# Hybrid trunk step with hierarchical mixture of experts: twelve expert weight buffers in two parities, first gather index on VectorE, final normalisation reordered

## The diff under test

The six raw buffers become twelve: six for even experts and six for odd ones (`mraw[x]`, x the parity), each with semaphores of its own, and a load for expert e now waits for the release by expert e - 2. The loops over experts are unrolled by two. All six units of expert 0 are loaded in the course of the last `w_o` block (before: two, the other four behind `res_done`), and those of expert 1 start once the last rows are in `vbuf`. The first two units of expert 0 are also copied by ScalarE inside the last `w_o` block. The index column of expert 0 is converted by VectorE straight behind the slot list (before: by GpSimd, which converts all the others as before). The matmuls that make the per-slot scales move from ahead of expert 0's gate and up matmuls to behind them, and VectorE's overflow lists from ahead of the experts to behind them. In the final normalisation the loads and stores are split in two column halves, and VectorE adds the left half of row tile q + 1 before it finishes tile q. Small tiles move to other places of the memory; a few semaphores are merged.

```diff
@@ -195,14 +196,20 @@
         a_w = a_h + Q * D * 4
         hT = at("hT", a_w, [P, 4, TN])
         g2b = at("g2b", a_w + 4 * TB, [P, D])
-        a_k = a_w + 4 * TB + D * 4
+        a_y = a_h + D * 4
+        a_k = a_y + 4 * UB
+        assert a_k >= a_w + 4 * TB + D * 4
         SQ1 = D * 3 // 4
         mjunk = work[:, 0:SQ1 // 2].bitcast(BF16)
 
 
         mraw_a = at("mraw_a", a_m, [P, 2, UNIT])
         mraw_b = at("mraw_b", 8 * UB, [P, 4, UNIT])
-        mraw = [mraw_a[:, x, :] for x in range(2)] + [mraw_b[:, x, :] for x in range(4)]
+        mraw_c = at("mraw_c", a_ct, [P, 2, UNIT])
+        mraw_d = at("mraw_d", a_y, [P, 4, UNIT])
+        assert a_ct + UB >= a_end
+        mraw = ([mraw_a[:, 0, :], mraw_a[:, 1, :], mraw_c[:, 0, :], mraw_c[:, 1, :], mraw_b[:, 0, :], mraw_b[:, 1, :]],
+                [mraw_b[:, 2, :], mraw_b[:, 3, :], mraw_d[:, 2, :], mraw_d[:, 3, :], mraw_d[:, 0, :], mraw_d[:, 1, :]])
         xg = at("xg", a_m + 2 * UB, [P, D])
...
@@ -510,37 +519,53 @@
                 sp.dma_start(raw[:, s, :].rearrange("p (k c) -> p k c", k=4),
                              w_o_v[:, 4 * kk:4 * kk + 4, nb * OW:(nb + 1) * OW]).then_inc(raw_in[s], 16)
 
-            def load_g(e, i):
+            def load_g(e, x, i):
 
                 src = (w_up_v if i % 2 else w_gate_v)[e][i // 2]
-                ge(sp, mlo, 4 * (e - 1) + i + 1)
-                sp.dma_start(mraw[i].rearrange("p (i m) -> p i m", i=2), src).then_inc(m_in[i], 16)
-
-            def load_d(e, k):
-                ge(sp, dn_done if k else dn_half, e)
-                sp.dma_start(mraw[4 + k], w_down_v[e][:, k, :]).then_inc(m_in[4 + k], 16)
+                ge(sp, mlo, 4 * (e - 2) + i + 1)
+                sp.dma_start(mraw[x][i].rearrange("p (i m) -> p i m", i=2), src).then_inc(m_in[x][i], 16)
+
+            def load_d(e, x, k):
+                ge(sp, dn_done if k else dn_half, e - 1)
+                sp.dma_start(mraw[x][4 + k], w_down_v[e][:, k, :]).then_inc(m_in[x][4 + k], 16)
 
             sp.wait_ge(ml_done, 4)
             for i in range(2):
-                load_g(0, i)
-            sp.wait_ge(res_done, NOB)
+                load_g(0, 0, i)
+            sp.wait_ge(y_done, KH)
+            load_g(0, 0, 2)
+            sp.wait_ge(gel_done, KH)
+            sp.wait_ge(out_in, 16 * 10)
+            load_g(0, 0, 3)
+            sp.wait_ge(unit_used, n_wo + NOB * NOU)
+            for k in range(2):
+                load_d(0, 0, k)
+            sp.wait_ge(htr, 4 * NOB)
+            sp.wait_ge(v_out, 16 * NOB)
+            for i in range(2):
+                load_g(1, 1, i)
             for i in range(2, 4):
-                load_g(0, i)
+                load_g(1, 1, i)
             for k in range(2):
-                load_d(0, k)
-            for e in range(1, 3):
-                for i in range(4):
-                    load_g(e, i)
-            with sp.Fori(2, NE - 1) as e:
-                for i in range(2):
-                    load_g(e + 1, i)
+                load_d(1, 1, k)
+            for i in range(4):
+                load_g(2, 0, i)
+
+            def pair(n):
+                for x in range(2):
+                    e = 2 * n + x
+                    for i in range(4):
+                        load_g(e + 1, 1 - x, i)
+                    for k in range(2):
+                        load_d(e, x, k)
+
+            with sp.Fori(1, NE // 2 - 1) as n:
+                pair(n)
+            for i in range(4):
+                load_g(NE - 1, 1, i)
+            for x in range(2):
                 for k in range(2):
-                    load_d(e - 1, k)
-                for i in range(2, 4):
-                    load_g(e + 1, i)
-            for e in range(NE - 2, NE):
-                for k in range(2):
-                    load_d(e, k)
+                    load_d(NE - 2 + x, x, k)
 
             sp.wait_ge(mlo, 4 * NE)
             sp.wait_ge(dn_done, NE)
@@ -566,14 +591,17 @@
             sp.nop()
 
 
+            halves = (slice(0, D // 2), slice(D // 2, D))
             for q in range(Q):
-                for k in range(2):
-                    sp.dma_start(yk[:, q, k, :], ybuf_v[k, :, q, :]).then_inc(yk_in[q], 16)
...
+                    for k in range(2):
+                        sp.dma_start(yk[:, q, k, c], ybuf_v[k, :, q, c]).then_inc(yk_in[q][h], 16)
             for q in range(Q):
-                sp.wait_ge(f_out, 2 * q + 2)
                 dst = y_sample.rearrange("b j d -> (b j) d") if q == Q - 1 else y_prompt[0][q * TQ:(q + 1) * TQ, :]
-                sp.dma_start(dst, yk[:, q, 0, :]).then_inc(f_st, 16)
-            sp.wait_ge(f_st, 16 * Q)
+                for h, c in enumerate(halves):
+                    sp.wait_ge(f_out, 2 * q + h + 1)
...
@@ -785,6 +813,17 @@
                 c = slice(b * OW, (b + 1) * OW)
                 act.dma_start(vbuf_v[:, :, c], xt2[:, :, c]).then_inc(v_out, 16)
 
+            def mhi_(e, x, i):
+
+                act.wait_ge(m_in[x][i], (e - x) * 8 + 16)
+                if isinstance(e, int) and e == 0:
+                    act.wait_ge(*((lo_done, n_wo + NOB * NOU) if i < 2 else (unit_used, n_wo + NOB * NOU - 3 + i)))
+                elif i < 2:
+                    act.wait_ge(gu_half, e)
+                else:
+                    act.wait_ge(gu_full, e)
+                act.activation(mHg[:, i, :], mraw[x][i], ACT.Copy).then_inc(mhi, 1)
+
             for i in range(NOB * NOU):
                 if i + 2 < NOB * NOU:
                     hi(n_wo + i + 2)
@@ -793,6 +832,8 @@
                 if i % NOU == 1 and i > NOU:
                     v_store(i // NOU - 1)
                 if i == NOB * NOU - 2:
+                    for x in range(2):
+                        mhi_(0, 0, x)
                     act.wait_ge(res_done, NOB - 1)
...
@@ -843,25 +875,24 @@
                 act.wait_ge(scl_done, e + 1)
                 act.activation(sg[0:C, :], gu[0:C, 0:DE], ACT.Silu, scale=scl[0:C, 0:1]).then_inc(silu_done, 1)
 
-            act.wait_ge(res_done, NOB)
-            for i in range(4):
-                mhi_(0, i)
-            act.wait_ge(h_rs, 1)
+            act.wait_ge(r_arg, 1)
             act.activation(stat[0:TQ, 2, 0:Q], stat[0:TQ, 1, 0:Q], ACT.Sqrt).then_inc(a_in_, 1)
-            act.wait_ge(r_arg, 1)
+            for x in range(2, 4):
+                mhi_(0, 0, x)
+            xh(0)
+            act.wait_ge(r_arg, 2)
             act.activation(cex[0:TQ], cex[0:TQ], ACT.Exp).then_inc(r_exp, 1)
...
@@ -1165,7 +1198,7 @@
...
-                if not first:
-                    at_(e - 1)
+            def scales():
+
+                pe.wait_ge(route_step, 3)
+                for m in range(2 * Q):
+                    ins = pe.matmul(PS[0:C, 7, 0:2 * NE], oc[0:TQ, m // Q, m % Q, :],
+                                    etog[0:TQ, m // Q, m % Q].rearrange("p e v -> p (e v)"), start=m == 0,
+                                    stop=m == 2 * Q - 1)
+                ins.then_inc(gsl_done, 1)
+
+            def body(e, x, last):
+                at_(e - 1)
                 gate_up(e)
                 if not last:
                     xt_(e + 1)
-                if not first:
-                    down(e - 1)
+                down(e - 1, 1 - x)
 
             xt_(0)
-            pe.wait_ge(etg_done, 1)
-            for m in range(2 * Q):
-                ins = pe.matmul(PS[0:C, 7, 0:2 * NE], oc[0:TQ, m // Q, m % Q, :],
-                                etog[0:TQ, m // Q, m % Q].rearrange("p e v -> p (e v)"), start=m == 0,
-                                stop=m == 2 * Q - 1)
-            ins.then_inc(gsl_done, 1)
             pe.wait_ge(pad_done, 4)
-            body(0, True, False)
-            body(1, False, False)
-            with pe.Fori(2, NE - 1) as e:
-                body(e, False, False)
-            body(NE - 1, False, True)
+            gate_up(0)
+            xt_(1)
+            scales()
+            body(1, 1, False)
+            with pe.Fori(1, NE // 2 - 1) as n:
+                for x in range(2):
+                    body(2 * n + x, x, False)
+            body(NE - 2, 0, False)
+            body(NE - 1, 1, True)
             at_(NE - 1)
-            down(NE - 1)
+            down(NE - 1, 1)
 
 
...
@@ -1755,10 +1793,17 @@
             for kk in range(2):
                 R(TS(tok2[:, kk, :], tokf[:, :], float(kk * TN + 1), None, ALU.add))
             dve.wait_ge(g2_in, 16)
+            def mlo_(e, x, i):
+                dve.wait_ge(mhi, 4 * e + i + 1)
+                TT(mLg[:, i, :], mraw[x][i], mHg[:, i, :].bitcast(F32), ALU.subtract).then_inc(mlo, 1)
+
             dve.wait_ge(xt2_in, 16 * Q)
             for i in range(NOB * NOU):
                 if i + 2 < NOB * NOU:
                     lo(n_wo + i + 2)
+                if i == NOB * NOU - 1:
+                    dve.wait_ge(unit_used, n_wo + NOB * NOU - 1)
+                    mlo_(0, 0, 0)
                 if i % NOU == NOU - 1:
                     residual(i // NOU)
...
             dve.wait_ge(slp_done, 1)
```

(152 more changed lines are left out.)

46 lines of the change are left out of this document (22 added, 24 removed).

## The computation

```python
def layer(h, conv_buf, s_re0, s_im0, lw):
    ...
    u = rmsnorm(h, norm1)
    p = u @ w_in
    xb, xc, xv, xs, ga, gb = jnp.split(...)
    yconv, new_buf = short_conv(xc * xv, conv_buf, conv_w)
    ya = (xb * yconv) @ w_conv_out
    ...                      # S5 scan over xs, gelu, gate with w_glu
    yb = ys @ w_ssm_out
    merged = jax.nn.sigmoid(ga) * ya + jax.nn.sigmoid(gb) * yb
    h = h + merged @ w_o
    h = h + hier_moe(rmsnorm(h, norm2), w_coarse, w_fine, w_gate, w_up, w_down)

def hier_moe(v, w_coarse, w_fine, w_gate, w_up, w_down):
    ...
    pc = jax.nn.softmax((t @ w_coarse).astype(jnp.float32), axis=-1)
    pg, gi = lax.top_k(pc, 1)               # one group of eight experts
    ...
    vals, ei = lax.top_k(lf_g, TOP_K_IN_GROUP)   # two experts in it
    wk = jax.nn.softmax(vals, axis=-1) * pg
    ...
    hg = jnp.einsum('td,edf->tef', t, w_gate)
    hu = jnp.einsum('td,edf->tef', t, w_up)
    act = jax.nn.silu(hg) * hu * gates[:, :, None].astype(t.dtype)
    out = jnp.einsum('tef,efd->td', act, w_down)

# trunk: rmsnorm(h, final_norm) at the end; the meta tokens' rows are dropped
```

## The kernel as it stood

| | before |
|---|---|
| time, median of 3 runs | 1583.95 us |
| profiled execution: time | 1584.01 us |
| profiled execution: span on the core | 1582.1 us |
| TensorE busy | 1470.3 us (93%) |
| VectorE busy | 951.2 us (60%) |
| ScalarE busy | 679.3 us (43%) |
| GpSimd busy | 424.4 us (27%) |
| granted TensorE clock, mean | 0.977 |
| data moved by DMA | 343.50 MB, mean 217 GB/s |

### Profiler output for the unedited kernel

How to read it: one execution, slowest core, us unless ns; L and a number is a source line. 1 busy time by engine, 2 the same in 40 slices (tenths; PEclk the granted TensorE clock), 3 DMA queues, 4 the chain that set the end, 5 groups by cost and what they waited for, 6 DMA issues and landing times.

```text
span 1582.1 us, 20135 instructions
## 1 busy us (share of the span) xinstructions
PE 1470.3 (93%) x7310; PEld 1155.8 (73%) x7310; DVE 951.2 (60%) x1231; ACT 679.3 (43%) x660; POOL 424.4 (27%) x560
## 2 busy tenths in 40 slices
PE   5999999999999999999999976999999898999993
PEld 4999899989999999999978864545544454454541
DVE  7779768899486343333444437665666666566524
ACT  6323322332322232222322254766666666666631
POOL 1399999939910000000000002111111111111100
PEclk9999999999999999999999986999999999999996
DMA  8334333333434346334344436999999999999955
GB/s 227 102 103 133 107 103 111 109 106 110 131 109 131 124 124 221 119 120 133 126 140 153 175 150 224 363 382 385 378 371 384 380 368 367 372 369 378 367 190 239
DMA packets 167231, 343.50 MB, mean 217 GB/s; under 512 B 25442, under 2 KB 112674, under 8 KB 155256
## 3 DMA queue, kind: packets, MB, share of 16 engines
q1 hardware_dynamic: 154672, 321.80, 58.4%
q0 software_dynamic: 5632, 15.96, 2.7%
q10 hardware_dynamic: 6872, 4.99, 1.0%
HBM read 336.89 MB, written 20.50 MB: 226 GB/s over the span
## 4 chain that ended last, share of the span: by engine, by line
PE 54%; DMA 26%; DVE 13%; ACT 5%; issue 2%; SPq 0%; POOL 0%; DVEq 0%; ACTq 0%; POOLq 0%
PE PS L1001 37%; DMA mraw_b<-w_up 23%; PE PS L1121 8%; DVE mLg L1820 4%; ACT mHg L811 4%; DVE spL L1317 2%; PE PS L1229 2%; PE PS L1209 1%; PE PS L981 1%; PE PS L1018 1%; DMA vbuf<-xt 1%; PE PS L960 1%; DMA xt<-x_sample 1%; PE PS L1030 1%; DVE tmp L1655 0%
## 5 line engine op out<-in xcount | busy, mean ns | idle before, releaser
L1001 PE MATMUL PS<-uHL,spH 128*128 128x384 f32 (+1 forms) x1984 | 517.4, 342 | 1.7 <-ACT tmp L735 1.0
L1317 DVE TENSOR_TENSOR spL<-raw,spH 128x2048 fp32r<-128x2048 f32 x100 | 236.9, 2369 | 270.9 <-ACT spH L601 269.6
L1001 PEld LDWEIGHTS PS<-uHL,spH 128*128 128x128 f32 x1984 | 360.1, 188 | 16.6 <-issue 14.5
L601 ACT ACTIVATE spH<-raw 128x2048 fp32r<-128x2048 f32 x100 | 191.4, 1914 | 392.8 <-PE PS L1001 297.5
L1001 PE MATMUL PS<-uHL,spL 128*128 128x384 f32 (+1 forms) x992 | 336.8, 340 | 0.0
L1209 PE MATMUL PS<-mHg,xT 128*128 128x512 f32 x512 | 212.8, 416 | 38.3 <-DVE mLg L1820 38.2
L1229 PE MATMUL PS<-mraw_b,aT 128*68 128x512 f32 x512 | 226.6, 596 | 2.0 <-ACT aT L824 2.0
L1820 DVE TENSOR_TENSOR mLg<-mraw_b,mHg 128x2048 fp32r<-128x2048 f32 x64 | 146.3, 2291 | 136.5 <-ACT mHg L811 136.5
L1209 PE MATMUL PS<-mLg,xT 128*64 128x512 f32 x512 | 207.4, 405 | 0.0
L1001 PEld LDWEIGHTS PS<-uHL,spL 128*128 128x128 f32 x992 | 187.3, 189 | 0.0
L1820 DVE TENSOR_TENSOR mLg<-mraw_a,mHg 128x2048 fp32r<-128x2048 f32 x64 | 143.9, 2288 | 62.2 <-ACT mHg L811 61.7
(11 more groups left out here) (329 smaller groups left out, 1655.8 us busy)
## 6 DMA issues: line engine op xcount, KB each, us to landing
raw<-w_in SPq DMA_DIRECT2D x64, 1024.0 KB, 5.8
mraw_b<-w_down SPq DMA_DIRECT2D x64, 1024.0 KB, 11.9
mraw_a<-w_gate SPq DMA_DIRECT2D x32, 1024.0 KB, 12.2
mraw_a<-w_up SPq DMA_DIRECT2D x32, 1024.0 KB, 12.7
mraw_b<-w_gate SPq DMA_DIRECT2D x32, 1024.0 KB, 13.3
mraw_b<-w_up SPq DMA_DIRECT2D x32, 1024.0 KB, 13.4
raw<-w_o SPq DMA_DIRECT2D x16, 1024.0 KB, 5.0
raw<-w_conv_out SPq DMA_DIRECT2D x8, 1024.0 KB, 5.5
```

The source lines that it names most:

```text
L601: act.activation(spH[:, s, :], raw[:, s, :], ACT.Copy).then_inc(hi_done, 1)
L1001: ins = pe.matmul(PS[:, b + m, 0:rhs.shape[3]], PT[w][:, s, k * UW + m * P:k * UW + (m + 1) * P], rhs[:, a, k0 + k, :], start=first and k ...
L1317: dve.tensor_tensor(spL[:, s, :], raw[:, s, :], spH[:, s, :].bitcast(F32), ALU.subtract).then_inc(lo_done, 1)
```

## Measured

The kernel needs nearly the same time, 0.38% less.

| | before | after |
|---|---|---|
| time, median | 1583.71 us (1580.70 to 1584.68, 6 runs) | 1577.92 us (1573.79 to 1579.45, 6 runs) |
| ratio | | 0.9962, 95% interval 0.9947 to 0.9976 |
| span of the profiled execution | 1582.1 us | 1575.5 us |
| expert 31 copied out of TensorE's banks | 1538.16 us | 1536.47 us |
| from there to the end | 43.9 us | 39.0 us |

The kernel is faster by 0.38%, about 6 us of the 25 us forecast. Of the 6.6 us between the two profiled spans, 4.9 us lie behind the last expert and 1.7 us in all that stands before.

A forecast was written before the change was run, and what follows sets the result against it. The prediction took raw weight transfers by DMA to bound the kernel from about 1000 us to the last expert. 21 us at the experts' start plus 4 us in the final normalisation made 25 us, so 1559 us, range 1547 to 1572.

The forecast's parts named there:

- the final normalisation: End of the kernel: the left sum and ScalarE's squares (1.16 us) leave the chain for two tiles; some 4 us off.
- what bounds the experts: From about 1000 us to the last expert: raw weight transfers bound, 17.88 us an expert against TensorE's 16.4; buffers don't shorten it.
- first step: Start of the experts: 17.2 us idle time and 11.9 us for four early loads, less 8 us estimated, leaves 21 us.
- second step: Start of the experts: TensorE begins expert 0 some 5 us sooner and can follow at 16.4 us an expert.
- third step: Long stretch of the experts: the period stays 17.88 us an expert, since the DMA engines are full already at 373 GB/s.
- the way to the other side: Experts' stage: up to ten loads in flight slow each other and the gathers, period 6% longer, 1593 us; slower 0.03.

## Looking back

### Why the prediction was wrong

**Main cause.** The kernel became faster by 6 us, and the cause is the final normalisation alone. With only that part of the change the kernel took 1577.7 us, the same as the 1577.9 us of the whole change, against about 1584 us before. The chain there shows it: from the finish of one row tile to the next it is 6.37 and 3.97 us where it was 7.67 and 7.67, because ScalarE's squares of the next tile no longer stand in between, and for the last tile VectorE's left sum doesn't either. The twelve raw buffers and the early loads, from which 21 of the 25 us were to come, gave a lead at the start and lost most of it again before the last expert: the stage ended 1.7 us sooner, which is within the spread of the runs.

**Right: what bounds the experts.** The prediction said that the weights' transfers bound the stage, at a DMA share of 1.00 and 373 GB/s, and that more buffers can't shorten the period. They didn't. The Trainium skill, in "DMA: Bandwidth & Descriptors", section "Where 436 GB/s comes from", puts the limit on transfers from HBM at about 358 GB/s for one core. The traces don't agree with the figure: all transfers together ran at 368 to 377 GB/s over 360 us and at 413 GB/s from 1020 to 1040 us, with one core in use, and the measurement decides. Which side of the transfer binds here no run shows.

**Right in size: the final normalisation.** The sum said that the left sum of about 2.4 us and the squares of 1.16 us leave the chain for two tiles, and put that at 4 us; measured were 4.9 us. The two figures for two tiles would make 7.1 us, and the prediction doesn't say how it came from there to 4. What happened is that the squares left both gaps between tiles, while the left sum left only the second (3.97 us instead of 7.67): in the first gap (6.37 us) the left sum of the third tile took the place of the second's. So the size was near, partly by luck.

**Wrong, first step: the engines' idle time at the start would mostly go.** The sum took 17.2 us of idle time between 940 and 1000 us and 11.9 us for four loads brought forward, 29 us, less an estimated 8. The loads did come forward, but by less: 2.6 MB more than before had been moved by 940 us, 7 us at 373 GB/s, since the kernel before had issued the same four loads at 935 to 937 us and moved part of them by then. And the idle time stayed, 15.6 us. It only moved, from waits for expert 0's splits (a split is ScalarE's rounded copy of a raw unit and VectorE's rest, which releases its buffer) to waits for expert 1's splits and expert 0's down matmuls. All twelve buffers were full at 976 us, and then the next load needs a buffer that only the compute chain gives back. So at 1000 us the lead was 3.7 MB, 9.8 us, not 21.

**Wrong, second step: TensorE would start expert 0 some 5 us sooner.** It started 0.4 us later and expert 1 3.2 us later. Two things took it. The gather of expert 0 ran beside expert 1's loads and took 9.70 us instead of 5.80. And VectorE, which works in order, stood 7.83 us in front of the copy of the slot scales, with the splits that release the buffers behind it. With the copy behind those splits the kernel took 1573.9 us; with expert 1's loads held back until the gather had landed, 1574.3 us. The Trainium skill, in "DMA: Bandwidth & Descriptors", section "Issuing engines are not separate DMA queues", says that transfers of all issuers run on the same 16 engines and interleave; this case's gather, issued by GpSimd beside SyncE's loads, agrees, with 6.05 us when it was alone and 9.70 beside them.

**Wrong, third step: the rate would be kept.** The prediction's 25 us took the period of an expert as unchanged. A slower period stood in it only as the way to the other side, at 6%. It came at about 1%: 18.10 us an expert where it had been 17.89, and from 1120 to 1480 us the kernel moved 133.21 MB where it had moved 134.38. Over the 480 us of the long stretch 0.87% is 4.2 us. Of the 192 raw loads the 60th landed 6.5 us sooner than before and the 180th 2.4 us, so most of the lead that was left went there (expert 9's matmuls start 5.1 us sooner than before, expert 31's 2.4 us, and the stage ends 1.7 us sooner). The kernel whose loads, from expert 9 on, waited for the expert just before, as in the kernel before the change, kept the rate: 17.84 us an expert, 135.56 MB in the stretch and 1570.3 us, 7.6 us less than the changed kernel. About 5 us of that is the period. Up to expert 9 it does the same as the changed kernel, and its matmuls of expert 9 start at 1112.1 us against 1112.9, but its 52nd load had already landed 3.4 us sooner, a difference between two executions that the edit can't have made. In all three kernels with the full depth the stretch moved 132.6 to 133.2 MB, and in all four with the small one 134.4 to 135.6 MB. The small depth came with another order of the loads each time, but a kernel that kept the changed kernel's order and lessened the depth a little moved 134.62 MB, so depth has at least a part in it. The loss is idle time of the DMA engines, not slower packets: they were busy for 98.4% of the stretch in the changed kernel and for 99.8% before, at the same busy time per MB.

**What stays open.** Why the engines stand idle more with more loads in flight isn't settled. The kernel of the middle depth, whose loads from expert 9 on waited for two units more than in the changed kernel, took 1574.6 us, but SyncE's issues were still held up in half of the cases, so the count of loads in flight and the held issues couldn't be told apart, nor a part of the order of the loads be ruled out. With three edits together (loads from expert 9 on released by the expert just before, the copy of the slot scales behind expert 1's first splits, and expert 1's loads held back until expert 0's gather had landed) the kernel took 1567.1 us. That leaves 8 us to the forecast. They are missing at the start and not in the long stretch: its 24th load landed 12.9 us sooner than before, its 180th 12.0 us, where the forecast had 21. What would win the rest there was not tried.

### What to carry to other kernels

Where the DMA engines are full, more buffers give only what the engines stood idle before, and that only if the compute chain returns the first buffers soon enough: read which instruction releases the first reused buffer, and what stands ahead of it on its engine. Give a load as much depth as hides its latency and no more; here four to five loads in flight kept the rate and eight lost 1 to 2% of it. Before bringing loads forward, count only what the kernel has not already moved by then. A time-critical small gather can be worth having the engines to itself when the loads beside it are not needed yet; here that gave 3.6 us, with intervals that still touch.

### What the runs showed of the hardware

An issue of a 1 MB load by SyncE takes 0.34 to 0.38 us with four or five loads in flight (the kernel before, 1120 to 1480 us). In the changed kernel, with about eight, its median is 2.4 us and the longest 7.05 us; SyncE's issues filled 317 of the 360 us there and 44 us in the kernel before. With the deeper queue the 16 DMA engines were busy for less of the time, 98.4% against 99.8%. The indirect gathers took longer from issue to landing as well: 8.3 to 8.5 us (medians) in the three kernels with the full depth, 7.5 to 7.9 in the four with the small one.
